# A decoder layer on one Trainium2 core: the first attention round spread into the query projections and the sample attention

## The chip, the core and the metric

The program runs on one core of one Trainium2 chip. The metric is the device time of one execution in microseconds (us), lower is better; runs of the same kernel are told by their median. Five engines work at once, each through its own list of instructions, and wait for each other at semaphores: TensorE (PE in the profile: matmuls and transposes through a matrix of weights; PEld is its weight load), VectorE (DVE), ScalarE (ACT), GpSimd (POOL) and SyncE (SP, which here only issues transfers). TensorE writes its results to eight banks of PSUM, from which DVE and ACT fetch them; everything else lies in SBUF or comes by DMA from device memory.

## What is computed

One layer of a hybrid decoder for 1024 prompt positions and 8 sequences of 4 sample positions (1056 rows of 1024 numbers, all float32). What matters here:

```python
mod = silu(c) @ w_ada + b_ada                    # conditioning, six parts of 1024 columns
sh_a, sc_a, gt_a, sh_f, sc_f, gt_f = split(mod, 6)
h = rms_norm(x) * (1 + sc_a) + sh_a
q, k, v, xl, yl, ga, gr = split(h @ w_in)        # one combined input projection
q, k = rope(q), rope(k)
o_attn = window_attention(q, k, v, sinks)        # prompt: blocks of 128 queries, own and previous block of keys
                                                 # sample: 128 cached keys and 4 new ones
xc = causal_conv(xl)                             # width 4
h_lru = rg_lru(xc)                               # gates: tanh of xc @ block-diagonal weights; a scan over positions
o_lru = h_lru * gelu(yl)
x = x + gt_a * rms_norm((sigmoid(ga) * (o_attn @ w_a) + sigmoid(gr) * (o_lru @ w_l)) @ w_out)
f = hierarchical_moe(rms_norm(x) * (1 + sc_f) + sh_f)   # 32 experts, two per row
y = x + gt_f * rms_norm(f)
```

The first block of 128 prompt queries has no previous block, so that its scores are 128 columns wide; all later blocks have 256. There are 16 heads, worked on in 8 pairs.

## The kernel before

Names: KC = 8, P = 128, GRP = 3 groups of GW = 352 columns, which together are the 1056 rows (TOK). A matmul of full precision here is made of three: each operand is split into a rounded upper part and a lower rest (`hp_up`, `hp_low` for the activations; `wA_up`, `wA_low`, `wB_up`, `wB_low` for two alternating weight tiles). `project` is 24 such matmuls for one group of 352 columns.

The order on each engine is the order in which its block of code is written; there is no planner. The stages that bear on the change, as PE goes through them:

1. First projections and V: the two key chunks, then nine tiles of V. Conditioning pieces are put between (`ada_piece`): two matmuls with 32 columns of weights each (the nine conditioning vectors, padded) and 512 moving columns of a `wlate` tile, into two of the four 32-row strips of a PSUM bank. An even piece fills strips 0 and 1, an odd one strips 2 and 3. SP loads each `wlate` tile (512 KB) once the piece two before it is done.
2. Query projections: the loop `for m in range(2, 10)`, eight chunks of three `project` calls. Around each chunk ACT copies the three results out of PSUM (`keep`), rounds the next weight tile (`round_pair`) and copies the halves of the heads crosswise (`swap`, four copies); DVE makes the lower part of the weights (`split_pair`) and the rotation (`rope`, three passes). PE waits before a `project` until the copy of the same group of the chunk before is done (`proj_kept`). The chunk's result is head pair m - 2 of `oT`.
3. Sample attention: `first_out` projects the first 128 channels of xl into banks 0 to 2, in whole calls and in thirds that fill waits; between stand the scores of the eight sequences, a softmax on DVE and ACT, transposes (`pS`, `pZ`), and the values. It ends with a copy by DVE into `oT` (`s_dve` 12).
4. Round 0, `pe_round(0, True)`: eight units (head pairs) of the first prompt block. A unit is: POOL stages the pair's queries (`qst`), PE makes the scores, DVE scales, masks and takes the maximum (`first`), ACT the exponentials, DVE divides by the sum (`second`), PE transposes (into `pp`'s place in PSUM), ACT copies to `pT`, PE multiplies with the values, ACT copies to `oT`. Unit s's scores stand in step s, its transposes in step s + 1, its values in step s + 2. In each step stands also a `slab`: 32 matmuls of 64 columns for one eighth of the second half of the conditioning. DVE puts the convolution of xl in between (`conv(0, 0)` to `conv(0, 3)`), and the last two steps hold the gate matmuls (`outs(0, 8)`, `outs(0, 9)`: `xc` times `wlg`), which need the finished convolution (`xc_ready`).
5. Rounds 1 to 7 (the same with 256 columns, and the projections of xl and yl of the next channels in every step), the branch projections, then 21 rounds of experts, whose weights are streamed.

## Time and profile before

| | us |
|---|---|
| median of 3 runs | 1675.39 |
| lowest and highest | 1673.97 and 1675.92 |
| the profiled execution | 1669.86 |
| its span in the trace | 1667.6 |
| TensorE busy | 1580.9 (95% of the span) |
| DVE, ACT, POOL busy | 721.5, 638.5, 139.0 |
| granted TensorE clock, mean | 0.987 of full |

The span is that of the instructions in the trace; 2.3 us of the execution lie around it. The profiled execution is one more run of the same kernel, and shorter than the median. Times of rows are counted from the span's start.

### The profile page before, as it was taken

How to read it: one execution, taken by the hardware profiler on the slowest of the kernel's cores; microseconds unless marked ns; L12 is line 12 of the kernel's file. 1: busy time of each engine (PE TensorE's matmuls, PEld its weight loads, DVE VectorE, ACT ScalarE, POOL GpSimd, SP SyncE). 2: the span in 40 equal slices, each digit the busy share in tenths (PEclk: the TensorE clock that was granted, in tenths of full speed). 3: DMA queues.
4: the chain of work that ended last, by engine and by line, in shares of the span. 5: the costliest groups of instructions: out<-in, count | busy, mean ns of one | idle time of the engine just before them, and what ended most of it. 6: DMA issues, size and time to landing. Idle time of an engine off the chain costs nothing. (4 is left out here: it accounts for less than half of the span.)

```text
span 1667.6 us, 27092 instructions
## 1 busy us (share of the span) xinstructions
PE 1580.9 (95%) x11041; PEld 1146.5 (69%) x11041; DVE 721.5 (43%) x1442; ACT 638.5 (38%) x1162; POOL 139.0 (8%) x218
## 2 busy tenths in 40 slices
PE   6999979999999989999999999988998999999997
PEld 2889958888888889999999989762333333333335
DVE  3523456777777664454455456660000000000007
ACT  4526546666676553343444354410110111111113
POOL 0000012122211000000000030000000000000002
PEclk9999999999999999999999999999999999999999
DMA  9451261222222385373447554989999999999998
GB/s 374 162 173 57 89 228 62 81 81 81 81 81 94 134 281 168 127 278 127 156 148 240 189 201 152 349 299 402 417 408 427 426 423 426 401 412 393 410 337 321
DMA packets 98866, 404.20 MB, mean 242 GB/s; under 512 B 13431, under 2 KB 42263, under 8 KB 85800
## 3 DMA queue, kind: packets, MB, share of 16 engines
q1 hardware_dynamic: 88816, 381.28, 59.9%
q0 software_dynamic: 6992, 17.78, 2.8%
q10 hardware_dynamic: 2936, 3.42, 0.6%
q8 instruction: 88, 1.44, 0.4%
q14 instruction: 34, 0.28, 0.0%
HBM read 364.37 MB, written 44.32 MB: 245 GB/s over the span
## 5 line engine op out<-in xcount | busy, mean ns | idle before, releaser
L1239 ACT ACTIVATE wup<-wraw 128x1024 fp32r<-128x1024 f32 x120 | 126.7, 1059 | 266.4 <-PE ps L2115 217.5
L1736 DVE TENSOR_TENSOR wlow<-wraw,wup 128x1024 fp32r<-128x1024 f32 x112 | 136.9, 1224 | 149.7 <-ACT wup L1239 149.3
L2115 PE MATMUL ps<-wg,xT 128*32 128x512 f32 (+2 forms) x1072 | 156.4, 611 | 11.2 <-DMA wg<-w_gate 10.3
L2115 PE MATMUL ps<-wu,xT 128*32 128x512 f32 (+2 forms) x1072 | 150.1, 597 | 5.3 <-DMA wu<-w_up 5.3
L2115 PE MATMUL ps<-wd,aT 128*32 128x512 f32 (+2 forms) x1072 | 148.4, 593 | 5.4 <-DMA wd<-w_down 4.0
L2115 PE MATMUL ps<-h_up,wup 128*128 128x384 f32 (+1 forms) x384 | 125.5, 327 | 3.2 <-DVE wlow L1736 3.2
L2115 PE MATMUL ps<-h_up,wlow 128*128 128x384 f32 (+1 forms) x384 | 124.5, 324 | 0.0
L2115 PE MATMUL ps<-h_low,wup 128*128 128x384 f32 (+1 forms) x384 | 124.1, 323 | 0.0
L2115 PEld LDWEIGHTS ps<-wd,aT 128*32 128x32 f32 (+2 forms) x1072 | 46.7, 117 | 103.7 <-issue 102.0
L2115 PEld LDWEIGHTS ps<-wg,xT 128*32 128x32 f32 (+2 forms) x1072 | 44.6, 119 | 105.5 <-issue 102.3
L2115 PEld LDWEIGHTS ps<-wu,xT 128*32 128x32 f32 (+2 forms) x1072 | 46.1, 117 | 93.9 <-issue 92.0
L2115 PE MATMUL ps<-hp_up,wA_up 128*128 128x352 f32 x312 | 107.0, 343 | 1.1 <-DVE hp_low L1493 1.1
L2115 PE MATMUL ps<-hp_up,wB_up 128*128 128x352 f32 x312 | 106.1, 340 | 1.6 <-ACT gB L1162 1.6
L1187 ACT ACTIVATE pp<-pp,ngm 128x257 f32<-128x257 f32 (+1 forms) x128 | 62.5, 490 | 103.5 <-DVE ngm L1621 103.4
L2115 PE MATMUL ps<-hp_up,wB_low 128*128 128x352 f32 x312 | 100.7, 323 | 0.0
L2115 PE MATMUL ps<-hp_up,wA_low 128*128 128x352 f32 x312 | 100.6, 323 | 0.0
L2115 PE MATMUL ps<-hp_low,wB_up 128*128 128x352 f32 x312 | 100.6, 323 | 0.0
L2115 PE MATMUL ps<-hp_low,wA_up 128*128 128x352 f32 x312 | 100.6, 323 | 0.0
L1429 ACT ACTIVATE aT<-ps 128x512 f32<-128x512 f32 x20 | 11.9, 597 | 231.2 <-PE ps L2615 231.2
L966 POOL COPY qst<-oT 64x128 f32<-64x128 f32 x128 | 69.2, 541 | 267.0 <-ACT oT L1218 262.5
L2057 DVE TENSOR_TENSOR sgm<-sgm,ps 128x512 f32<-128x512 f32 x20 | 13.8, 688 | 167.2 <-ACT sgm L1421 167.2
L2115 PEld LDWEIGHTS ps<-h_up,wup 128*128 128x128 f32 x384 | 72.8, 190 | 4.1 <-issue 3.8
(415 smaller groups left out, 3206.4 us busy)
## 6 DMA issues: line engine op xcount, KB each, us to landing
wg<-w_gate SPq DMA_DIRECT2D x32, 2048.0 KB, 15.6
wu<-w_up SPq DMA_DIRECT2D x32, 2048.0 KB, 15.2
wd<-w_down SPq DMA_DIRECT2D x32, 2048.0 KB, 14.1
wraw<-w_ga SPq DMA_DIRECT2D x24, 512.0 KB, 3.5
wraw<-w_gr SPq DMA_DIRECT2D x24, 512.0 KB, 3.5
wraw<-w_at SPq DMA_DIRECT2D x24, 512.0 KB, 3.5
wraw<-w_lr SPq DMA_DIRECT2D x24, 512.0 KB, 3.5
wraw<-w_out SPq DMA_DIRECT2D x24, 512.0 KB, 3.5
```

The source lines that it names most:

```text
L966: pool.tensor_copy(qst[half, u % 4, a, :], oT[half, u, i * P:(i + 1) * P]).then_inc(u_staged, 1)
L1187: ins = act.activation(pp[:, s % 2, a, c0:], pp[:, s % 2, a, c0:], ACT.Exp, bias=ngm[:, s % 2, a:a + 1], scale=-1.0, accum_out=sme[:, s % ...
L1239: act.activation(wup[n % UP][:, :, :], wraw[n % RAW][:, :, :], ACT.Copy).then_inc(w_rounded, 1)
L1429: act.activation(aT[:, :, :], ps[:, 6, :].rearrange("p (m c) -> p m c", c=P), ACT.Copy).then_inc(a_kept, 1)
L1736: V.tensor_tensor(low_part(n)[:, :, :], wraw[n % RAW][:, :, :], wup[n % UP][:, :, :].bitcast(F32), ALU.subtract).then_inc(w_split, 1)
L2057: V.tensor_tensor(sgm[:, :], sgm[:, :], ps[:, 2, :], ALU.mult).then_inc(ch_moe, 1)
L2115: return pe.matmul(out, lhsT, rhs, start=start, stop=stop, skip_group_check=True)
```

## The change

Round 0 as a stage of its own is gone. Units 0 to 6 go into the query projections: while chunk m is projected, unit m - 4 is transposed after the first group, and after the third group come the scores of unit m - 3 and the values of unit m - 4. Unit 6 is finished between the calls of `first_out`, unit 7 runs inside the sample attention. They use one buffer each of their own (`qst_0`, `pp_0`, `pT_0`) instead of four and two. ACT does a unit's exponentials between the two halves of `swap`; DVE does `first` and `second` between the first pass of the rotation (`rope_begin`) and the other two (`rope_end`). The slabs are replaced by pieces 16 to 31, and all pieces of the query projections, and those in V, now come in pairs (an even and the odd one behind it, back to back): three pairs in V, eleven in the query projections (`ada_slot`). `first_out(2)` is one whole call after the sample scores. The convolution of the first channels stands on DVE behind the sample softmax; the gate matmuls stand at the sample attention's end, right before round 1. SP loads the next xl weights without slabs ahead of them.

```diff
-        def slab_bank(s):
-            return (s - 1) % 3 if s else 7
+        def ada_slot(t):
+            return (10 + t - 1, 10 + t) if t % 2 and t < 22 else ()
...
-            for m in range(2, 10):
-                if m < 4:
-                    for n in (2 * m + 6, 2 * m + 7):
-                        ada_piece(n)
-                sp.wait_ge(proj_done, 3 * m + 3)
-                w, ld = ((wA, ld_wA), (wB, ld_wB))[m % 2]
-                src = I["w_qk"][m + 2] if m < 8 else I[("w_xl", "w_yl")[m - 8]][0]
-                sp.dma_start(w[:, :, :], src).then_inc(ld, 16)
-                if m == 9:
-                    for n in (14, 15):
-                        ada_piece(n)
+            for n in ada_slot(1):
+                ada_piece(n)
+            for t in range(3 * KC):
+                for n in ada_slot(t + 2) if t % 2 else ():
+                    ada_piece(n)
+                if t % 3 == 2:
+                    m = t // 3 + 2
+                    sp.wait_ge(proj_done, 3 * m + 3)
+                    w, ld = ((wA, ld_wA), (wB, ld_wB))[m % 2]
+                    src = I["w_qk"][m + 2] if m < 8 else I[("w_xl", "w_yl")[m - 8]][0]
+                    sp.dma_start(w[:, :, :], src).then_inc(ld, 16)
...
-            slab_half(16)
-            slab_half(17)
-            sp.wait_ge(s_pe, 3)
+            xl_weights(1)
             sp.wait_ge(st_kws, 32)
-            slab_half(18)
-            sp.wait_ge(s_pe, 8)
-            slab_half(19)
             sp.wait_ge(s_dve, 12)
             sp.dma_start(o_dram[:, :, SEQ:TOK], oT[:, :, SEQ:TOK]).then_inc(st_o, 16)
-            xl_weights(1)
-            for n in range(20, N_LATER):
-                slab_half(n)
...
-            pool.wait_ge(rope_done, 10)
+            pool.sem_inc(u_out, 4)
             pool.wait_ge(v_kept, TILES)
+            pool.wait_ge(ld_masks, 16)
+            pool.memset(qst_0[:, :, :], 0.0).then_inc(u_staged, 1)
+            pool.wait_ge(u_staged, 1)
+            for u in range(KC):
+                pool.wait_ge(rope_done, u + 3)
+                ge(pool, u_scores, u)
+                for a in range(2):
+                    half = slice(HD * a, HD * a + HD)
+                    pool.tensor_copy(qst_0[half, a, :], oT[half, u, 0:P]).then_inc(u_staged, 1)
             pool.wait_ge(s_pe, 7)
-            pool.wait_ge(ld_small, 16 * N_SMALL)
-            pool.wait_ge(ld_late, 16 * N_LATE)
-            pool.wait_ge(ld_masks, 16)
             pool.memset(qst[:, :, :, :], 0.0).then_inc(u_staged, 1)
-            pool.wait_ge(u_staged, 1)
-            pool.sem_inc(u_out, 4)
-            for i in range(BLKS):
+            pool.wait_ge(u_staged, 2 * KC + 2)
+            for i in range(1, BLKS):
...
+            def exp_0(u):
+                act.wait_ge(u_negmax, u + 1)
+                for a in range(2):
+                    ins = act.activation(pp_0[:, a, :], pp_0[:, a, :], ACT.Exp, bias=ngm[:, u % 2, a:a + 1], scale=-1.0,
+                                         accum_out=sme[:, u % 2, a:a + 1])
+                ins.then_inc(u_exp, 1)
+            def keep_turned_0(u):
+                act.wait_ge(u_turned, u + 3)
+                act.activation(pT_0[:, :, :], ps[:, 3 if u == 7 else 6, 0:2 * P].rearrange("p (a q) -> p a q", a=2), ACT.Copy).then_inc((u_kept, u_kept_a)[u % 2], 1)
+            def keep_out_0(u):
+                act.wait_ge(u_pv, u + 3)
+                act.activation(oT[:, u, 0:P], ps[:, 7, 0:P], ACT.Copy).then_inc(u_out, 1)
...
                     if g == 0:
+                        if m >= 4:
+                            keep_turned_0(m - 4)
                         round_pair((m + 1) % 2, (m + 1) // 2 + 1)
-                swap(m, oT[:, m - 2, :])
-            def store_mod(g):
-                act.dma_start(mod_dram[g].rearrange("j r n -> (j r) n"), modq[:, g, :]).then_inc(st_mod, 16)
+                swap(m, oT[:, m - 2, :], 0)
+                if m >= 3:
+                    exp_0(m - 3)
+                swap(m, oT[:, m - 2, :], 1)
+                if m >= 4:
+                    keep_out_0(m - 4)
+                if m == 6:
+                    store_mod(0)
...
+            store_mod(1)
+            keep_turned_0(6)
+            act.wait_ge(rope_done, 10)
+            keep_xl_0(0)
+            keep_xl_0(1)
+            keep_out_0(6)
...
+            exp_0(7)
...
+                if hf == 0:
+                    keep_xl_0(2)
+            keep_turned_0(7)
+            act.wait_ge(st_kws, 32)
+            round_pair(1, 6)
             act.wait_ge(s_dve, 12)
...
+            keep_out_0(7)
+            round_pair(0, 7)
+            for s in (KC, KC + 1):
+                keep_outs(0, s, [o for o, part in halves_at(s)])
...
+            def first_0(n):
+                dve.wait_ge(u_scores, n + 1)
+                V.tensor_copy(pp_0[:, :, P:P + 1].rearrange("p a k -> p (a k)"), nsink[:, 2 * n:2 * n + 2])
+                for a in range(2):
+                    ins = V.tensor_tensor_reduce(pp_0[:, a, 0:P], ps[:, 4 if n == 7 else 3, a * P:(a + 1) * P],
+                                                 masks[:, P:2 * P], -SCALE,
+                                                 nsink[:, 2 * n + a:2 * n + a + 1], ALU.add, ALU.min, ngm[:, n % 2, a:a + 1])
+                ins.then_inc(u_negmax, 1)
+            def second_0(n):
+                dve.wait_ge(u_exp, n + 3)
+                u(V.reciprocal(rcp[:, n % 2, :], sme[:, n % 2, :]))
+                V.tensor_scalar(pp_0[:, 0, 0:P], pp_0[:, 0, 0:P], rcp[:, n % 2, 0:1], None, ALU.mult)
+                V.tensor_scalar(pp_0[:, 1, 0:P], pp_0[:, 1, 0:P], rcp[:, n % 2, 1:2], None, ALU.mult).then_inc(u_norm, 1)
...
+                if m in (5, 9):
+                    g = m // 4 - 1
+                    dve.wait_ge(ada_done, PIECES + N_LATER_1 * (g + 1))
+                    c(add_bias(g))
+                    scale_mod(g)
+                rope_begin(m, oT[:, m - 2, :])
+                if m >= 3:
+                    first_0(m - 3)
+                    second_0(m - 3)
+                rope_end(m, oT[:, m - 2, :])
...
+            first_0(7)
...
-                    dve.wait_ge(ada_done, PIECES + N_SLAB)
-                    c(add_bias(0))
-            scale_mod(0)
-            dve.wait_ge(s_pe, 8)
-            for p in range(2):
-                ins = V.tensor_copy(oT[:, 4 * p:4 * p + 4, SEQ:TOK].rearrange("p j (b t) -> p b j t", b=NB),
-                                    ps[:, 6, P * p:P * (p + 1)].rearrange("p (b j t) -> p b j t", b=NB, j=4))
-            ins.then_inc(s_dve, 1)
...
-            dve_round(0, True)
-            dve.wait_ge(ada_kept, PIECES + KC + 1)
-            c(add_bias(1))
-            scale_mod(1)
+            for j in range(3):
+                conv(0, j)
+            dve.wait_ge(s_pe, 8)
+            for p in range(2):
+                ins = V.tensor_copy(oT[:, 4 * p:4 * p + 4, SEQ:TOK].rearrange("p j (b t) -> p b j t", b=NB),
+                                    ps[:, 6, P * p:P * (p + 1)].rearrange("p (b j t) -> p b j t", b=NB, j=4))
+            ins.then_inc(s_dve, 1)
+            conv(0, 3)
+            split_pair(1, 6)
+            split_pair(0, 7)
+            dve.wait_ge(st_kws, 32)
+            dve.wait_ge(s_dve, 12)
...
-                if t in (3, 5, 7):
-                    ada_piece(3 + t // 2)
+                if t in (2, 5, 8):
+                    for n in (2 * (t // 3) + 4, 2 * (t // 3) + 5):
+                        ada_piece(n)
+            def scores_0(u):
+                pe.wait_ge(u_staged, 2 * u + 3)
+                for a in range(2):
+                    ins = mm(ps[:, 4 if u == 7 else 3, a * P:(a + 1) * P], qst_0[:, a, :], kT[:, u // 4, P:2 * P], True, True)
+                ins.then_inc(u_scores, 1)
+            def turn_0(u):
+                pe.wait_ge(u_norm, u + 1)
+                for a in range(2):
+                    ins = pe.transpose(ps[:, 3 if u == 7 else 6, a * P:(a + 1) * P], pp_0[:, a, 0:P], ident[:, :])
+                ins.then_inc(u_turned, 1)
+            def values_0(u):
+                pe.wait_ge((u_kept, u_kept_a)[u % 2], u // 2 + 2)
+                pe.wait_ge(u_out, u + 4)
+                for a in range(2):
+                    v0 = u // 4 * P + HD * a
+                    ins = mm(ps[HD * a:HD * a + HD, 7, 0:P], vtok[:, 1, v0:v0 + HD], pT_0[:, a, :], True, True)
+                ins.then_inc(u_pv, 1)
+            pe.sem_inc(u_turned, 2)
+            pe.sem_inc(u_pv, 2)
...
-                    if (m, g) < (3, 2):
-                        ada_piece(7 + 3 * (m - 2) + g)
+                    if g == 0 and m >= 4:
+                        turn_0(m - 4)
+                    if g == 2 and m >= 3:
+                        scores_0(m - 3)
+                    if g == 2 and m >= 4:
+                        values_0(m - 4)
+                    for n in ada_slot(3 * (m - 2) + g):
+                        ada_piece(n)
...
-            ada_piece(12)
-            ada_piece(13)
-            for o in range(2):
-                first_out(o).then_inc(proj_done, 1)
+            first_out(0).then_inc(proj_done, 1)
+            turn_0(6)
+            first_out(1).then_inc(proj_done, 1)
+            values_0(6)
...
-            ada_piece(14)
-            ada_piece(15)
-            first_out(2, range(0, 2))
+            scores_0(7)
+            first_out(2).then_inc(proj_done, 1)
+            pe.wait_ge(u_out, 4 + 7)
...
-            first_out(2, range(2, 4))
+            pe.wait_ge(s_act, 3)
+            turn_0(7)
...
-            first_out(2, range(4, KC)).then_inc(proj_done, 1)
...
+            values_0(7)
+            for s in (KC, KC + 1):
+                outs(0, s)
...
-            pe_round(0, True)
```

PE in the query projections, at the border of chunks 5 and 6 (`wB` is chunk 5's weight tile, `wA` chunk 6's). Before, one `project` runs into the next:

```order
L2115 MATMUL ps<-hp_low,wB_up_105 128x352
L2115 MATMUL ps<-hp_up,wB_low 128x352
L2115 MATMUL ps<-hp_up,wA_up_98 128x352
L2115 MATMUL ps<-hp_low,wA_up_98 128x352
L2115 MATMUL ps<-hp_up,wA_low 128x352
```

Now (`qst_119`, `pT_120` and `pp_121` are `qst_0`, `pT_0` and `pp_0`; the transposes stand behind the next chunk's first group):

```order
L2175 MATMUL ps<-hp_up,wB_low 128x352
L2175 MATMUL ps<-kT,qst_119 128x128 x2
L2175 MATMUL ps<-pT_120,vtok 64x128 x2
L2175 MATMUL ps<-wlate_96,cE 32x512 x2
L2175 MATMUL ps<-wlate_97,cE 32x512 x2
L2175 MATMUL ps<-hp_up,wA_up_98 128x352
...
L2175 MATMUL ps<-hp_up,wA_low 128x352
L2291 MATMUL ps<-ident,pp_121 128x128 x2
L2175 MATMUL ps<-hp_up,wA_up_98 128x352
```

Scores, values and a pair of pieces have moved between the two chunks, transposes between two groups.

PE from the sample attention's transposes on. Before (the third call of `first_out` comes in parts between these rows; the last rows are the first steps of round 0):

```order
L2274 MATMUL ps<-ident,pS 128x128 x4
L2278 MATMUL ps<-ident,pZ 32x128 x4
L2115 MATMUL ps<-hp_up,wA_up_98 128x352
...
L2115 MATMUL ps<-pTn,vtok 64x128 x4
L2115 MATMUL ps<-pTs,vc 64x16 x32
...
L2115 MATMUL ps<-kT,qst 128x128 x2
L2115 MATMUL ps<-wslab_100,cE 32x64 x16
L2115 MATMUL ps<-wslab_101,cE 32x64 x16
```

Now (the last rows but one are the gate matmuls and round 1's first scores):

```order
L2367 MATMUL ps<-ident,pS 128x128 x4
L2371 MATMUL ps<-ident,pZ 32x128 x4
L2291 MATMUL ps<-ident,pp_121 128x128 x2
L2175 MATMUL ps<-pTn,vtok 64x128 x4
L2175 MATMUL ps<-pTs,vc 64x16 x32
L2175 MATMUL ps<-pT_120,vtok 64x128 x2
L2175 MATMUL ps<-xc,wlg 128x352 x6
L2175 MATMUL ps<-kT,qst 128x256 x2
L2175 MATMUL ps<-hp_up,wA_up_99 128x352
```

Nothing of `first_out` is left between the transposes and the values, and round 1 follows the gate matmuls at once.

DVE behind the sample softmax. Before, the copy into `oT` follows and then round 0's units, with the convolution between them:

```order
L1593 COPY pZ<-pS 128x4x4
L1548 TENSOR_TENSOR modq<-ps,badaq 128x512
L1592 TENSOR_TENSOR pS<-pS,rcs 128x528
L1593 COPY pZ<-pS 128x4x4
L1551 SCALAR_TENSOR_TENSOR modq<-modq,addc,gainq 128x512
L1600 COPY oT<-ps 128x8x4x4 x2
L1608 MEMSET xlp 128x3
L1619 COPY pp<-nsink 128x2
```

Now:

```order
L1663 COPY pZ<-pS 128x4x4
L1694 COPY lcur<-lvec 128x8
L1695 TENSOR_SCALAR xc<-xlp,lcur 128x1024
L1696 TENSOR_SCALAR xc<-xls,lcur 128x32
L1699 SCALAR_TENSOR_TENSOR xc<-xlp,lcur,xc 128x1024
...
L1771 COPY oT<-ps 128x8x4x4 x2
L1699 SCALAR_TENSOR_TENSOR xc<-xlp,lcur,xc 128x1024
L1700 SCALAR_TENSOR_TENSOR xc<-xls,lcur,xc 128x32
L1703 COPY tail<-xlp 128x3
L1704 COPY tail<-xls 128x24
L1518 TENSOR_TENSOR wB_low<-wB,wB_up_102 128x1024
L1518 TENSOR_TENSOR wA_low<-wA,wA_up_99 128x1024
```

The whole convolution now stands in one block, with the copy into `oT` before its last step and both weight splits behind it.

## Rows read from the trace of the kernel before

**Rows 1.** The page: busy us, share of the span and instructions of each engine.

```profile
PE 1580.9 (95%) x11041; PEld 1146.5 (69%) x11041; DVE 721.5 (43%) x1442; ACT 638.5 (38%) x1162; POOL 139.0 (8%) x218
```

**Rows 2.** Busy us by stretch: PE, PEld, DVE, ACT, POOL, clock, DMA share, GB/s.

```profile
97.90:196.30 98.40, 98.40 (x603) 92.88 (x602) 35.68 (x29) 49.81 (x60) 0.00 (x0) 1.00 0.24 79
...
220.90:258.60 37.70, 27.71 (x605) 19.16 (x604) 20.31 (x80) 17.58 (x67) 8.47 (x16) 0.86 0.56 195
...
300.00:700.00 400.00, 389.25 (x2444) 355.64 (x2443) 270.33 (x629) 235.21 (x495) 51.90 (x90) 1.00 0.35 122
...
1060.00:1640.00 580.00, 550.40 (x4083) 223.46 (x4082) 90.33 (x190) 90.09 (x155) 44.80 (x47) 0.98 0.97 396
```

**Rows 3.** Timeline of PE, round 0 and the first scores of round 1.

```profile
234.73 1.10 PE L2115 MATMUL ps<-wslab,cE 128*32 128x64 f32 x64
235.76 0.44 PE L2333 MATMUL ps<-ident,pp 128*128 128x128 f32 x2
...
236.50 0.71 PE L2115 MATMUL ps<-kT,qst 128*128 128x128 f32 x4
...
251.21 0.69 PE L2333 MATMUL ps<-ident,pp 128*128 128x128 f32 x2 [2.72 <-DVE pp L1632]
...
252.45 3.89 PE L2115 MATMUL ps<-xc,wlg 128*128 128x352 f32 x6
...
258.62 1.03 PE L2115 MATMUL ps<-kT,qst 128*128 128x256 f32 x4
```

**Rows 4.** Busy us by stretch, all instructions, columns as in the second group.

```profile
251.20:256.30 5.10, 5.09 (x14) 2.47 (x14) 2.53 (x3) 1.77 (x4) 2.88 (x4) 0.50 0.00 0
```

**Rows 5.** Timeline of PE, query projections: start, us, instruction; idle before it in brackets.

```profile
106.96 1.05 PE L2115 MATMUL ps<-wlate,cE 128*32 128x512 f32 x4
...
111.99 1.05 PE L2115 MATMUL ps<-wlate,cE 128*32 128x512 f32 x4
...
196.26 1.06 PE L2115 MATMUL ps<-wlate,cE 128*32 128x512 f32 x8
```

**Rows 6.** Timeline of ACT, the last two query chunks.

```profile
184.83 0.47 ACT L1080 ACTIVATE oT<-ps 128x352 f32<-128x352 f32 x1 [3.39 <-PE ps L2115]
185.33 4.37 ACT L1088 ACTIVATE turned<-oT 32x1056 f32<-32x1056 f32 x4
...
196.37 0.46 ACT L1080 ACTIVATE oT<-ps 128x352 f32<-128x352 f32 x1 [3.38 <-PE ps L2115]
```

**Rows 7.** Timeline of DVE: a unit's first step, and what follows its last.

```profile
237.00 0.16 DVE L1619 COPY pp<-nsink 128x2 f32<-128x2 f32 x1
...
239.23 1.34 DVE L1643 SCALAR_TENSOR_TENSOR xc<-xlp,lcur,xc 128x1024 f32<-128x1024 f32 x1
```

**Rows 8.** Timeline of PE, sample attention.

```profile
205.05 0.23 PE L2115 MATMUL ps<-mask_s,identb 128*128 128x132 bf16 x1
...
209.23 1.06 PE L2115 MATMUL ps<-wlate,cE 128*32 128x512 f32 x8
...
212.74 0.66 PE L2274 MATMUL ps<-ident,pS 128*128 128x128 f32 x4 [1.29 <-DVE pZ L1593]
...
214.28 0.66 PE L2274 MATMUL ps<-ident,pS 128*128 128x128 f32 x4 [0.45 <-DVE pZ L1593]
...
216.27 0.65 PE L2115 MATMUL ps<-pTn,vtok 32*64 32x128 f32 x8
...
218.82 0.43 PE L2115 MATMUL ps<-hp_up,wA_up 128*128 128x352 f32 x1
```

**Rows 9.** Timeline of ACT, sample attention.

```profile
213.43 0.60 ACT L1132 ACTIVATE pTs<-ps 128x512 f32<-128x512 f32 x1 [2.14 <-PE ps L2274]
```

**Rows 10.** Busy us by stretch, instructions on tile xc alone: PE, PEld, DVE, ACT.

```profile
234.40:249.00 14.60, 0.00 (x0) 0.00 (x0) 5.82 (x8) 0.00 (x0) 1.00 0.58 213
```

**Rows 11.** Tile qst on POOL up to 260 us: ns min/median/max, first and last start.

```profile
L966 POOL COPY qst<-oT x24: 282/288/1392, 216.7 to 257.5; 64x128 f32<-64x128 f32 x24
```

**Rows 12.** Tile wlate: all 16 transfers of 512 KB, from issue to landing.

```profile
DMA to landing us min/median/max: 3.1/5.0/8.0
```

More of the change, by code:

```diff
@@ L1146, in keep_outs @@
                     act.wait_ge(lru_done, i)
-                if s == KC and not (isinstance(i, int) and i == 0):
+                if s == KC and i:
                     act.wait_ge(lru_in, i)
@@ L1179, in lru_step, with act_round @@
                     act.activation(gC[:, :], gC[:, :], ACT.Tanh, scale=GELU_C).then_inc(y_tanh, 1)
-            def act_round(i, first=False):
-                c0 = P if first else 0
+            def act_round(i):
                 for s in range(KC + 2):
@@ L1220, in act_round @@
                         keep_outs(i, s, [o for o, part in halves_at(s) if part])
-                        if not first:
-                            lru_step(i, s)
+                        lru_step(i, s)
             def round_source(q, g, raw, up):
@@ L1547, in add_bias @@
             def add_bias(g):
-                return V.tensor_tensor(modq[:, g, :], modq[:, g, :] if g else ps[:, 4, :], badaq[:, g, :], ALU.add)
+                return V.tensor_tensor(modq[:, g, :], ps[:, 4 + g, :], badaq[:, g, :], ALU.add)
             def scale_mod(g):
@@ L1686, in lru_step, with dve_round @@
                     V.scalar_tensor_tensor(h, gC[:, :], 0.5, h, ALU.mult, ALU.mult).then_inc(lru_done, 1)
-            def dve_round(i, begin=False):
+            def dve_round(i):
                 for s in range(KC + 2):
@@ L1693, in dve_round @@
                         l(V.tensor_copy(xls[:, :, 0:XPAD], stc[:, bass.ds(i, 1), :, :].rearrange("p a b t -> p (a b) t")))
-                    if not begin and s < KC:
+                    if s < KC:
                         lru_step(i, s)
-                    if not begin and 4 <= s < KC:
+                    if 4 <= s < KC:
                         conv(i, s - 4)
@@ L1699, in dve_round @@
                         second(i, s)
-                    if begin and 3 <= s < 7:
-                        conv(i, s - 3)
                     if s == 1 and i >= 2:
                         split_pair(1, 5 + i)
-                    if s == 3 and i == 0:
-                        split_pair(1, 6)
-                    if s == (7 if begin else 6) and i + 1 < KC:
+                    if s == 6 and i + 1 < KC:
                         split_pair(0, 7 + i)
@@ L1709, in dve_round @@
                         split_pair(1, 5 + KC)
-                    if not begin and s >= KC:
+                    if s >= KC:
                         lru_step(i, s)
-                    if not begin and s == 3:
+                    if s == 3:
                         lru_step(i, "scan")
-            dve_round(0, True)
-            dve.wait_ge(ada_kept, PIECES + KC + 1)
-            c(add_bias(1))
-            scale_mod(1)
+            for j in range(3):
[10 more added lines that the diff above has]
+            dve.wait_ge(s_dve, 12)
             for i in range(1, BLKS):
@@ L2330, in pe_round @@
                         for a in range(2):
-                            for hf in blocks:
+                            for hf in range(2):
                                 q = 2 * a + hf
```

144 lines of the change are left out of this document (60 added, 84 removed).

## The prediction

> **What bounds the kernel now.** The page's busy times come first: TensorE is busy for 95% of the span (PEld is its own weight load), no other engine for half of it [rows 1]. That is an average, so the second view is busy time by stretch [rows 2]. In the query projections PE is busy for 98.40 of 98.40 us, while DVE has work for 35.68, ACT for 49.81 and POOL for none: PE is the bound there and the others have room. In round 0 PE is busy for only 27.71 of 37.70 us, at a mean clock of 0.86, and DVE, ACT and POOL are not full either: the units' chain of steps and the slabs' transfers bound it, not an engine. From 300 to 700 us PE is busy again for 389 of 400, and in the expert stage (1060 to 1640) the DMA engines are at 0.97 and 396 GB/s. Nothing there counts from the start of the program: the expert weights begin at semaphores that PE's last steps raise. What the front loses or gains therefore reaches the end in full.
>
> The timeline of round 0 shows how its time goes [rows 3]. A step is a slab (1.03 us to the next start), transposes and values (0.74 together) and scores (0.71). The longest wait is the 2.72 us before 251.21, for DVE. Behind it the granted clock is 0.50 for 5.10 us [rows 4], the lower of TensorE's two levels (1.2 GHz); PE had been idle before it fell. So the first three gate matmuls took 3.89 us.
>
> **The change, part by part.** I add up what the query projections get longer by, and then what the stretch from their end (196.26, where the last chunk's work ends and a pair of pieces begins [rows 5]) to round 1's first scores (258.62 [rows 3]) gets shorter by. It is 62.4 us long now.
>
> *Query projections, longer.* Two copies of the same group in neighbouring chunks lie 11.54 us apart [rows 6], three projections, so one is 3.85. Two single pieces with a projection between them start 5.03 apart [rows 5]: a piece costs 1.18, of which 0.13 is the break beyond its 1.05. A pair takes 1.06 in the same view, as four strips run side by side, so I take 1.19. Five singles go and eleven pairs come: 13.1 - 5.9 = +7.2. Six scores at 0.71, +4.3. Five times transposes and values at 0.74 and once transposes at 0.44 [rows 3], +4.1. The six transposes break a running projection, 6 x 0.13 = +0.8; scores and values stand where a break is counted already or where their busy time has it in. For the breaks my bounds are 0 and 0.25 each, over 12 of them from -0.8 to +2.2. Together **+16.4**. V has three pairs for three singles: no change.
>
> What lies beside this costs nothing as long as it is hidden. A chunk lasts about 15 us then. Per chunk ACT gets four more instructions, at most 0.6 us each by its larger copy in [rows 9], on top of half of its time; DVE at most 2.23 (a unit's first instruction to the end of its last, ACT's exponentials included [rows 7]); POOL two copies. The weight tiles are rounded and split on the same two engines, by the order of their work some 5 us before PE needs them. If the cover were gone, up to 4.6 us would be paid in each of seven chunks, 32 us.
>
> *From the query projections to round 1, after.* Times from the projections' end. Scores of unit 6 and values of unit 5, 1.1; first call of `first_out` to 4.95; transposes of unit 6 to 5.45; second call to 9.3; values of unit 6 to 9.65. The sample scores take 4.18 (205.05 to 209.23 [rows 8]), to 13.85; scores of unit 7 to 14.65; the whole third call to 18.5. The softmax is no later than that for the first transposes: they began 7.69 after the sample scores [rows 8], which is 17.35 now; the second four 9.23 after, 18.9. DVE's steps for unit 7 replace the conditioning's additions between them. Two sets of transposes at about 0.9 (an estimate: 0.66 for the first four, the others behind them) end at 20.3. ACT's first copy begins 0.7 behind the first of them [rows 9, 8], at 19.2; four copies of some 0.5 net and, in their middle, the third group of xl (0.5, as the copy in [rows 6]) run to 21.7. PE does unit 7's transposes and waits about 1.0 us. The sample values take 2.55 (216.27 to 218.82 [rows 8]), to 24.3, unit 7's values to 24.7.
>
> The convolution is what comes last. It cannot start before ACT has copied the third group of xl, at 20.7, though its data are projected at 18.5 and DVE is free at 19. Its eight passes take 5.82 us [rows 10]; the copy into `oT` and the small copies add about 1.2 (an estimate from the 0.16 of a small copy in [rows 7]). It ends at 27.7: PE is idle for 3.0 us. After a gap of 2.72 the clock was low for 5.10 us, so I count it low here too: three gate matmuls at 3.85, then 1.25 us more at half speed and 1.3 at full, 6.4 in all, and round 1 begins at 34.1. Both weight splits on DVE (1.2 each, an estimate from the convolution's passes) end near 30, before PE asks for them. This stretch goes from 62.4 to 34.1, **-28.3**.
>
> *Sum.* 16.4 - 28.3 = -11.9: 1669.86 of the profiled execution becomes 1658.0. That execution is 5.5 us below the median; taken off the median, 1675.39 - 11.9 = **1663.5**. A check from the other side: idle time before is 9.99 in round 0 [rows 2] and 1.74 in the sample attention [rows 8], after 4.0, so -7.7; eight slabs -8.2; pieces, 11 pairs for five singles and two pairs, +5.0; breaks of the transposes +0.8; the lower clock about -2 (0.14 of 37.70 is 5.3 us of clock in round 0, part of it in idle time; after, 2.6 as counted above). That gives -12.1.
>
> *A rule weighed against the trace.* Beside the convolution POOL now clears `qst` and stages round 1's first four units, eight copies. A copy there takes 0.288 us at the median and 1.392 at the longest [rows 11]; the pass of DVE was 1.34 long [rows 7]. So in round 0, where the same two meet, it was POOL that waited a pass. My sum takes that: the convolution pays nothing. The Trainium skill, SBUF — State Buffer, "Who interferes with whom", says that a DVE instruction with two SBUF inputs and a GpSimd instruction that reads SBUF exclude each other for a whole instruction, and that whichever issues first holds the other off. By that rule DVE could be the one held off here, and the sum would be -11.0 to -9.6; the maximum in the row agrees with such an exclusion but shows POOL on the losing side.
>
> **The rivals.**
> 1. *Transposes that come too early.* PE reaches a unit's transposes 1.1 + 3.85 = 4.95 us after the previous projection, 6.1 where a pair stands between. By then ACT must have copied the group (0.57 [rows 6]), half of `swap` (2.19, to 2.76) and the unit must be through DVE, ACT and DVE again, 2.23 in [rows 7], 5.0 at the worst. For: the margin is nothing at the worst. Against: DVE's first step runs beside `swap`, so that 4.3 is likelier. Each us beyond 4.95 costs three us over the three chunks without a pair, and beyond 6.1 six. One or two us late give -9 to -3: 1666 to 1672.
> 2. *The convolution is held off by POOL.* Three passes waiting a copy each, or all eight copies ahead of them: 0.9 to 2.3 us, 1664 to 1666.
> 3. *The clock stays up* in the last gap. Then the gate matmuls take 3.8 instead of 6.4: 1661. Against it stands [rows 4].
> 4. *Pairs land late, and the kernel gets slower.* Each slot needs 1 MB that SP can only ask for when the slot before is done, about 9.9 us earlier (two projections, a unit's steps, a pair). Landing took 3.1 to 8.0 us for 512 KB [rows 12], the 8.0 among other loads; the DMA share is 0.24 in this stage [rows 2], which speaks against it. Every us beyond 9.9 costs 11. From a landing of 11.0 on the gain is gone; at 11.5 the kernel takes about 1681.
> 5. *The change does not do what it says*: a later stage waits for something else and gives the gain back, 1675. For it: the expert stage is bound by DMA; against: its loads are released by PE's steps.
>
> **How the numbers follow.** My forecast 0.64, rival 1 0.12, rival 2 0.10, rival 3 0.05, rival 4 0.05, rival 5 0.04. The forecast's own range, from the breaks, is 1662 to 1666. The range of 1660 to 1670 takes in most of rivals 1 to 3. A measurement of this kernel can tell about 0.2%, 3.4 us, from no change. Faster by more than that are the forecast, rivals 2 and 3 and nearly all of rival 1: 0.90. Within it: rival 5 and the rest of 1, 0.05. Slower: rival 4, 0.05.
>
> **What the new profile would show.** Right: PE busy without idle in the query projections, which end 16 us later, with no wait for `wlate` or for DVE at the transposes; from there to round 1's first scores 34 us; in it one wait of about 1 us for ACT's copies, one of about 3 us for DVE's convolution, and a granted clock of 0.50 behind it; round 1 and the experts as before, all earlier by 12. Wrong: idle time before the transposes inside the projections, or before `wlate` matmuls; a convolution longer than 7 us or one that starts later than 21 us after the projections' end; or a span of the later stages that has grown.

## The result, and the profile after

The changed kernel took 1658.55 us (median of 4 runs, 1658.1 to 1659.49), the kernel before 1674.68 beside it (4 runs, 1669.45 to 1675.92). The ratio is 0.9911, 95% interval 0.9893 to 0.9929: 14.9 us less. The direction is as forecast; the time lies 1.45 us below the range's lower end and 4.95 below the forecast. The profiled execution took 1659.49 us, with a span of 1657.2.

The page's first part, after; it answers to [rows 1]:

```profile
PE 1577.0 (95%) x10593; PEld 1144.2 (69%) x10593; DVE 723.1 (44%) x1442; ACT 637.5 (38%) x1154; POOL 141.4 (9%) x219
```

The shares say nothing of the change; the stretches do. Busy time by stretch, after (columns as in [rows 2]): the query projections, from there to round 1's first scores, and the gate matmuls alone.

```profile
98.06:210.03 111.97, 111.97 (x724) 99.41 (x721) 46.69 (x81) 57.19 (x94) 7.98 (x15) 1.00 0.47 151
210.03:244.80 34.77, 29.90 (x270) 23.25 (x269) 21.92 (x58) 18.73 (x50) 6.77 (x11) 0.85 0.26 77
238.15:244.80 6.65, 6.65 (x12) 3.96 (x13) 2.12 (x2) 2.62 (x5) 0.00 (x0) 0.54 0.02 3
```

PE has no idle time in the 111.97 us. Before, the query projections were 98.27 long (97.99 to 196.26 [rows 5]) and the rest 62.36 (to 258.62 [rows 3]). So the one is 13.7 longer and the other 27.6 shorter, 13.9 us in all between these two executions.

PE at the border of two chunks and behind the next group, after (answers to [rows 5] and to the steps in [rows 3]):

```profile
138.21 0.61 PE L2175 MATMUL ps<-kT,qst 128*128 128x128 f32 x4
138.75 0.44 PE L2175 MATMUL ps<-pT,vtok 128*64 128x128 f32 x4
139.12 0.43 PE L2175 MATMUL ps<-hp_up,wB_up 128*128 128x352 f32 x1
...
143.07 0.38 PE L2291 MATMUL ps<-ident,pp 128*128 128x128 f32 x2
143.38 1.06 PE L2175 MATMUL ps<-wlate,cE 128*32 128x512 f32 x8
144.37 0.43 PE L2175 MATMUL ps<-hp_up,wB_up 128*128 128x352 f32 x1
...
158.04 0.38 PE L2291 MATMUL ps<-ident,pp 128*128 128x128 f32 x2
158.18 0.41 PE L2175 MATMUL ps<-hp_up,wA_up 128*128 128x352 f32 x1
162.19 1.06 PE L2175 MATMUL ps<-wlate,cE 128*32 128x512 f32 x8
```

From start to start, scores cost 0.54, values 0.37, transposes 0.31 and the pair 0.99, with a break of about 0.1 before the projection goes on: nothing waits between them. Where no pair stands behind the transposes (158.04), the projection starts 0.14 later and takes 4.01 in place of 3.85: 0.30 in all.

PE from the sample scores to round 1, after (answers to [rows 8] and the end of [rows 3]):

```profile
219.75 0.22 PE L2175 MATMUL ps<-mask_s,identb 128*128 128x132 bf16 x1 [0.27 <-issue]
...
230.07 0.44 PE L2291 MATMUL ps<-ident,pp 128*128 128x128 f32 x2
231.43 0.65 PE L2175 MATMUL ps<-pTn,vtok 32*64 32x128 f32 x8 [0.92 <-ACT pTn L1176]
...
233.90 0.57 PE L2175 MATMUL ps<-pT,vtok 128*64 128x128 f32 x4
238.15 2.10 PE L2175 MATMUL ps<-xc,wlg 128*128 128x352 f32 x3 [3.68 <-DVE tail L1704]
...
244.80 1.03 PE L2175 MATMUL ps<-kT,qst 128*128 128x256 f32 x4
```

Two longer waits are left: 0.92 us for ACT's copies and 3.68 for the convolution. Behind the second the granted clock is 0.54, the lower of the two levels (1.2 GHz) for nearly all of it, and the twelve gate matmuls (three in the row shown) take 6.65 us.

DVE, then POOL, in the same place, after:

```profile
230.45 0.81 DVE L1694 COPY lcur<-lvec 128x8 f32<-128x8 f32 x1 [1.68 <-ACT xls L1157]
231.30 0.83 DVE L1695 TENSOR_SCALAR xc<-xlp,lcur 128x1024 f32<-128x1024 f32 x1
...
237.84 0.16 DVE L1704 COPY tail<-xls 128x24 f32<-128x24 f32 x1
```

```profile
230.29 0.95 POOL L954 MEMSET qst<- 128x1024 f32 x1 [10.99 <-PE ps L2371]
231.31 4.25 POOL L961 COPY qst<-oT 64x128 f32<-64x128 f32 x6
```

The convolution waits for ACT's copy of xl, as foreseen. Its first small copy is 0.81 us long, beside POOL's clearing. From this copy's start to the end of the last it takes 7.55 us, more than the 7 that I had named as a sign of being wrong.

The weight tiles of the pieces, after (answers to [rows 12]):

```profile
DMA to landing us min/median/max: 3.8/4.7/7.7
```

### The profile page after: what moved, and what is told of

Its sections match the earlier page's. It is cut to its first block and busy times, and to the rows that moved or that the text cites. A ratio compares the mean times of both kernels' runs of the same rounds, so it can differ in the third digit from the quotient of the medians.

```text
span 1657.2 us, 26165 instructions
## 1 busy us (share of the span) xinstructions
PE 1577.0 (95%) x10593; PEld 1144.2 (69%) x10593; DVE 723.1 (44%) x1442; ACT 637.5 (38%) x1154; POOL 141.4 (9%) x219
## 5 line engine op out<-in xcount | busy, mean ns | idle before, releaser
L2175 PE MATMUL ps<-wd,aT 128*32 128x512 f32 (+2 forms) x1072 | 151.9, 600 | 6.9 <-DMA wd<-w_down 6.2
L1462 ACT ACTIVATE aT<-ps 128x512 f32<-128x512 f32 x20 | 11.9, 597 | 229.5 <-PE ps L2687 229.5
L1229 ACT ACTIVATE pp<-pp,ngm 128x257 f32<-128x257 f32 x112 | 56.2, 504 | 84.6 <-DVE ngm L1677 84.5
L961 POOL COPY qst<-oT 64x128 f32<-64x128 f32 x112 | 63.1, 563 | 244.2 <-ACT oT L1251 239.4
```

Source lines behind the costliest of these rows:

```text
L961: pool.tensor_copy(qst[half, u % 4, a, :], oT[half, u, i * P:(i + 1) * P]).then_inc(u_staged, 1)
L1229: ins = act.activation(pp[:, s % 2, a, :], pp[:, s % 2, a, :], ACT.Exp, bias=ngm[:, s % 2, a:a + 1], scale=-1.0, accum_out=sme[:, s % 2, a ...
L1462: act.activation(aT[:, :, :], ps[:, 6, :].rearrange("p (m c) -> p m c", c=P), ACT.Copy).then_inc(a_kept, 1)
L2175: return pe.matmul(out, lhsT, rhs, start=start, stop=stop, skip_group_check=True)
```

## The experiments

The table has the lengths of stages in every profile taken but that of before_thin_slabs, counted between first starts in PE's timeline: of the query projections, of the sample scores, of round 1's first projection, of the branch products and of the experts' first matmul. "Experts and tail" runs to the end of the span.

| profile of | query proj. begin at | query proj. | sample attention to round 1 | rounds 1 to 7 | branch | experts and tail |
|---|---|---|---|---|---|---|
| before | 97.99 | 107.06 | 54.25 | 322.57 | 535.78 | 549.95 |
| before_again | 96.76 | 107.06 | 52.55 | 322.63 | 535.58 | 550.22 |
| before_look | 99.46 | 107.06 | 55.39 | 322.56 | 535.41 | 551.22 |
| before_pairs | 97.10 | 104.72 | 55.78 | 322.54 | 535.41 | 550.65 |
| after | 98.06 | 121.69 | 25.73 | 322.17 | 535.29 | 554.26 |
| after_again | 98.39 | 121.82 | 25.65 | 322.28 | 536.59 | 552.27 |
| singles | 96.68 | 133.97 | 25.05 | 322.19 | 535.09 | 553.72 |
| exp_late | 100.44 | 133.87 | 24.42 | 322.30 | 534.42 | 551.55 |
| pool_late | 100.90 | 121.82 | 24.66 | 322.20 | 534.98 | 553.24 |
| conv_early | 98.24 | 121.69 | 23.39 | 322.21 | 534.09 | 551.98 |
| fill_scores | 98.29 | 121.69 | 21.76 | 321.49 | 534.91 | 551.76 |
| both | 99.80 | 121.69 | 20.63 | 321.42 | 536.08 | 549.58 |
| both_copy | 96.59 | 122.39 | 20.84 | 321.76 | 535.28 | 553.04 |

**Both kernels again (before_again, after_again).**

> The kernel before, unchanged, timed against itself. Theory A (the step that failed is the base: the profiled execution of 1669.86 is what this kernel takes beside the changed one, and the median of 1675.39 comes from other conditions): 1669 to 1671 here, ratio 1.000. Theory B (the median is right and the profiled execution was an uncommon one): 1674 to 1676, ratio 1.000. The second profile also shows whether the beginning (up to the first query projection, 97.90 us in the first profile) and the expert stage (1117.65 to the last matmul, 542.3 us) repeat to within 1 us.

> The changed kernel, unchanged. Theory A: 1658 to 1659.5 and a ratio of 0.9930 to 0.9935, that is 11 to 12 us less, as the sum of -11.9 had it. Theory B: the same time with a ratio near 0.9905, 16 us less. In the profile, by both: 111.97 us of query projections and 34.8 us from their end to round 1's first scores, within 0.3 us.

The kernel before took 1671.95 against itself (11 runs, 1667.04 to 1676.93) and 1673.29 (15 runs, 1669.35 to 1675.93), ratio 0.9997 (0.9986 to 1.0009). The changed kernel took 1653.98 (5 runs, 1653.16 to 1659.29), ratio 0.9897 (0.9882 to 0.9912), 17 us less. So theory A fails: the ratio is not that of a sum of -11.9. Theory B's ratio of 0.9905 lies in the interval, but its base of 1674 to 1676 fails: executions of the kernel before are spread over 10 us, and 1675.39 lies in the upper part. The profiled one of 1669.86 lies in the lower. The changed kernel is spread too: three of its five executions took 1653.2 to 1654.0, the profiled one and another 1658.8 and 1659.3.

**One more look at before (before_look).**

> The kernel before, unchanged, for one more profile. The time between the start of the sample scores and round 1's first projection was 54.25 and 52.55 us in its two profiles, 25.73 and 25.65 in those of the changed kernel. If round 0 is the part that differs between executions of the kernel before (its slabs come by DMA, its clock falls behind waits), it lies outside 52.5 to 54.3 here or another wait is its longest; if it is the beginning or the experts, those differ by more than 1 us.

It took 1673.29 us. The column "sample attention to round 1" is the finding: from the sample scores to round 1 the kernel before took 52.55, 54.25, 55.39 and 55.78 us, the changed one 25.73 and 25.65. The beginning differs by about as much (96.76 to 99.46 us). PE's waits in before_look, between 206 and 262 us (in total, times, longest):

```profile
PE ps L2115 <- DMA wslab<-w_ada: 5.2, 5, 3.4
PE ps L2333 <- DVE pp L1632: 4.0, 3, 2.7
```

In before_again the same view has 1.9 us for slabs. Transfers of slabs that land at other times are a part of what varies.

**Pairs alone (before_pairs).**

> The kernel before with four of its five single pieces in the query projections in two pairs; the slabs and round 0 stay. If a pair costs what a single does (1.10 and 1.11 us in the runs so far), the query projections get 2.2 us shorter (98.3 to 96.1), and the kernel 1670 to 1671, 2 us less than before. Rival: the second piece of a pair is not yet loaded, waits show at the weight tiles' matmuls, and nothing is gained. Its profile is also a further look at the beginning, round 0 and the experts of the kernel before: by the theory that the profiled executions of before were lucky ones, one of them is longer here by 1 to 3 us than in the two profiles so far (beginning 50.2, sample attention's start to the end of the first gate matmuls 52.6 and 54.3, experts 542.3); by its rival all three repeat within 0.5.

```diff
-                    if (m, g) < (3, 2):
-                        ada_piece(7 + 3 * (m - 2) + g)
+                    for n in {(2, 0): (7,), (2, 2): (8, 9), (3, 1): (10, 11)}.get((m, g), ()):
+                        ada_piece(n)
```

1669.02 us, ratio 0.9982 (0.9969 to 0.9996). The query projections are 2.34 shorter: four singles cost two pairs and 2.34 more, so a single costs 1.18, as summed, if a pair costs 1.19, and 1.14 if it costs 1.10. The time is in line with that, 2.6 below the median beside it.

**Pieces one by one (singles).**

> The changed kernel with the 22 pieces of the query projections one by one, one behind each projection, instead of in eleven pairs. The sum has 1.18 for a single and 1.19 for a pair, the changed kernel's trace 1.10 for a pair: 26.0 for 12.1, so that the query projections last 13.9 us longer (125.9 us), and the kernel 1671 or so, which takes back nearly the whole gain. Rival: the pair's gain is only the number of matmuls in a row, and a single costs less than 1.18 where units stand beside it: 8 to 10 us.

```diff
-                    for n in ada_slot(3 * (m - 2) + g):
-                        ada_piece(n)
+                    t = 3 * (m - 2) + g
+                    if 1 <= t <= 22:
+                        ada_piece(9 + t)
```

1668.57 us (12 runs), ratio 0.9981 (0.9968 to 0.9994). The query projections are 12.28 us longer, between the two expectations. Eleven pieces that lay beside others now stand alone and cost 12.28, so one costs 1.12, about what a pair costs. Without the pairs most of the gain is gone.

**Round 0 with thin slabs (before_thin_slabs).** With another conditioning, rows go to other experts, so that the total (1747.29 us) says nothing; only round 0 is read.

> The kernel before with a quarter of each slab: one of four steps of its sum and a quarter of its weights are left out (24 of 32 matmuls a slab, 0.77 us, 6.2 us in all, and three quarters of its 4 MB). If round 0 is bound by its slabs and their transfers, it gets shorter by 6.2 plus the 3.5 us of waits for slabs: 28 us instead of 37.7 and 36.0, and the kernel 9 to 10 us faster. If the units' chain of steps binds it (PE to DVE to ACT to DVE to PE), the waits only move to the transposes and it gets 2 to 4 us shorter.

```diff
-                    for k in range(4):
+                    for k in range(1):
...
-                sp.dma_start(wslab[n % 4][:, :, :, :], I["w_ada2"][n // 2 - KC, n % 2])
+                sp.dma_start(wslab[n % 4][:, 0:1, :, :], I["w_ada2"][n // 2 - KC, n % 2][:, 0:1])
```

From the sample scores to round 1 it took 50.78 us, 1.8 to 5.0 less than the kernel before, although 6.2 us of matmuls and most of the transfers are gone. PE in round 0:

```profile
237.38 0.43 PE L2115 MATMUL ps<-wslab,cE 128*32 128x64 f32 x16
239.75 0.69 PE L2333 MATMUL ps<-ident,pp 128*128 128x128 f32 x2 [1.93 <-DVE pp L1632]
...
251.57 0.69 PE L2333 MATMUL ps<-ident,pp 128*128 128x128 f32 x2 [2.46 <-DVE pp L1632]
```

From the end of the first of these two waits to the end of the second, then the same stretch in the kernel before (columns as in [rows 2]):

```profile
239.75:251.57 11.82, 7.62 (x59) 4.47 (x59) 8.66 (x33) 5.21 (x22) 3.71 (x7) 0.50 0.02 5
239.37:251.21 11.84, 5.98 (x155) 4.16 (x155) 8.68 (x33) 5.22 (x22) 3.72 (x7) 0.94 0.31 116
```

The stretch is as long with 59 matmuls at the lower clock as with 155 at nearly the full one, and DVE's work is the same: there the units' chain over DVE and ACT, with the convolution on DVE, sets the pace. For the rest of round 0 the run does not show what bounds it, as two things changed at once. PE lost work, and its mean granted clock over the round fell to 0.67, from 0.87 before:

```profile
222.53:258.78 36.25, 28.03 (x232) 17.93 (x233) 20.84 (x83) 17.21 (x67) 8.90 (x18) 0.67 0.23 66
218.90:258.62 39.72, 29.73 (x617) 21.16 (x617) 20.86 (x83) 17.60 (x67) 8.92 (x18) 0.87 0.56 191
```

So a shorter conditioning there gave little; how much of it the clock took back is not known.

**The chain's price (exp_late).**

> The changed kernel with ACT's exponentials of a unit behind both halves of the swap instead of between them, so that every unit's chain in the query projections ends 2.17 us later. In the changed kernel's trace DVE's last step of a unit ends 0.37 us before PE's transposes where no pair stands between and 1.0 to 1.4 where one does. If rival 1's price is right, the transposes now wait 1.8 us in the chunks of units 1, 3, 5 and 6 and 0.8 to 1.2 in those of units 0, 2 and 4: 9 to 11 us in all, 1664 to 1667 and a ratio of 0.995. Rival: DVE's first pass is later too and each wait adds to the next chunk (a chain that feeds itself): more than 15 us. If the chain had more room than it seems: under 5 us.

```diff
                 swap(m, oT[:, m - 2, :], 0)
+                swap(m, oT[:, m - 2, :], 1)
                 if m >= 3:
                     exp_0(m - 3)
-                swap(m, oT[:, m - 2, :], 1)
```

PE's waits in the query projections and the first calls of `first_out`:

```profile
PE ps L2291 <- DVE pp L1616: 9.5, 7, 1.7
```

The waits are as foreseen. The projections are 12.18 longer, 2.7 more than the waits. About 1.7 of that is the clock: behind the second wait it was 0.51 from 150.25 to 153.75, and behind the other six it stayed at 1.00. The time is 1668.99, ratio 0.9979 (0.9966 to 0.9992): above what I expected. Rival 1 was a real danger: 2.17 us of delay on ACT costs most of the gain.

**The wait in front of the gate matmuls (fill_scores, conv_early, pool_late).**

> The changed kernel with the first two scores of round 1 (1.03 us each) in front of the gate matmuls, so that they lie in TensorE's wait for the convolution. Theory C (the low clock behind the wait follows from the wait's length): the wait falls from 3.68 to about 1.6 us, round 1's later steps begin 2.1 us earlier, and if the clock stays at 1.00 the gate matmuls take 3.8 instead of 6.65 us as well: 5 us less than the changed kernel, 1653.5. Theory D (the clock falls whatever the wait): 2 us less, 1656.5. Rival: POOL's staging of the second unit is late, so that scores wait for it and nothing is gained.

```diff
             values_0(7)
+            scores(1, 0)
+            scores(1, 1)
             for s in (KC, KC + 1):
                 outs(0, s)
...
                     if s < KC:
+                        if i > 1 or s > 1:
+                            scores(i, s)
```

```profile
234.48 3.67 PE L2175 MATMUL ps<-kT,qst 128*128 128x256 f32 x8
238.38 3.79 PE L2175 MATMUL ps<-xc,wlg 128*128 128x352 f32 x12 [0.23 <-DVE tail L1704]
```

1650.82 us, ratio 0.9872 (0.9857 to 0.9887), 3.2 below the changed kernel of the same group, though the two intervals overlap; in the profile the stretch is 3.97 shorter. The wait is 0.23, and the gate matmuls run at the full clock. But the scores take 3.67 us at a clock of 0.54, behind the 0.92 us wait and the sample values. Neither theory has it: the low clock came earlier, and cost 1.6.

> The changed kernel with ACT's copy of the third group of xl ahead of the copies of the sample transposes instead of between them. If the convolution waits only for this copy, it starts at 228.9 instead of 230.45 us in the changed kernel's times, ends 1.5 us earlier, and TensorE's wait falls from 3.68 to about 2.1 us: 1.5 us less than the changed kernel if the clock still falls behind the wait, up to 4 if it does not. Rival: the copy delays the sample attention's chain on ACT by its 0.5 us, and the values come later; then 0.5 us more or nothing.

```diff
             exp_0(7)
+            keep_xl_0(2)
             for hf in range(2):
...
-                if hf == 0:
-                    keep_xl_0(2)
```

```profile
229.26 0.17 DVE L1693 COPY lcur<-lvec 128x8 f32<-128x8 f32 x1 [0.30 <-ACT xls L1157]
229.47 0.81 DVE L1694 TENSOR_SCALAR xc<-xlp,lcur 128x1024 f32<-128x1024 f32 x1
230.32 1.14 DVE L1695 TENSOR_SCALAR xc<-xls,lcur 128x32 f32<-128x32 f32 x1
```

1655.61 us, ratio 0.9905 (0.989 to 0.992): by time alone not told from the changed kernel. In the profile the stretch is 2.34 shorter. The convolution starts 1.4 earlier, counted from the sample scores, and the clock falls for less long (gate matmuls 5.44). The 0.17 of the small copy and the 1.14 of the next (0.30 in the changed kernel) show that POOL's clearing moved on to another victim.

> The changed kernel with POOL's clearing of the staging buffer and the staging of round 1's units held until the convolution is done. If POOL's 0.95 us clearing is what makes DVE's small copy ahead of the convolution 0.81 instead of 0.17 us long, that copy is 0.17 here, the convolution ends 0.65 us earlier and the wait in front of the gate matmuls is 3.0 us; if POOL's copies also hold the passes off, more. If rival 2 is wrong, the passes and the copy stay as they are. Time: 0 to 1 us less than the changed kernel, since round 1's first unit is staged 2.5 us before its scores.

```diff
             pool.wait_ge(s_pe, 7)
+            pool.wait_ge(xc_ready, 2)
             pool.memset(qst[:, :, :, :], 0.0).then_inc(u_staged, 1)
```

```profile
233.42 0.17 DVE L1695 COPY lcur<-lvec 128x8 f32<-128x8 f32 x1 [1.68 <-ACT xls L1158]
233.63 0.81 DVE L1696 TENSOR_SCALAR xc<-xlp,lcur 128x1024 f32<-128x1024 f32 x1
234.48 0.30 DVE L1697 TENSOR_SCALAR xc<-xls,lcur 128x32 f32<-128x32 f32 x1
234.81 1.28 DVE L1700 SCALAR_TENSOR_TENSOR xc<-xlp,lcur,xc 128x1024 f32<-128x1024 f32 x1
```

1654.27 us, ratio 0.9891 (0.9872 to 0.991). The small copy is 0.17, the passes are as long as beside POOL's copies, and the stretch is 1.1 shorter. So POOL's clearing held DVE off for 0.64 us, and its copies did not.

**Together (both, both_copy).**

> The two edits together: round 1's first two scores ahead of the gate matmuls, and ACT's copy of the third group of xl ahead of the copies of the transposes. Each alone moved round 1's project work 3.9 and 2.4 us ahead of the changed kernel's in the profile. If both take from one wait, the wait (0.23 us left with the first alone) is gone and the second can give 1 us at most, for the convolution then ends before the scores do: 1649.5 to 1651. If the low clock at the scores (3.67 us for 2.06 us of work) goes as well: 1 to 1.5 us more.

> The kernel with both edits (round 1's first scores ahead of the gate matmuls, the copy of xl's third group ahead of the copies of the transposes), and DVE's copy of the sample result into oT behind the convolution's last step instead of ahead of it. The wait left in front of the gate matmuls (1.18 us there) falls by the copy's 0.4 us if the convolution is all that they wait for, and the time by as much, 1650.5 to 1651: less than the timing can tell, so that the profile decides. Rival: what waits for the copy (the store of the sample result, ACT's further steps) becomes late and nothing is gained.

`both` joins the edits of fill_scores and conv_early. `both_copy` also moves one step on DVE:

```diff
-            for j in range(3):
+            for j in range(4):
                 conv(0, j)
             dve.wait_ge(s_pe, 8)
...
-            conv(0, 3)
```

PE in `both`, then in `both_copy`:

```profile
235.59 1.99 PE L2174 MATMUL ps<-kT,qst 128*128 128x256 f32 x8
238.76 3.79 PE L2174 MATMUL ps<-xc,wlg 128*128 128x352 f32 x12 [1.18 <-DVE tail L1703]
```

```profile
233.33 3.37 PE L2173 MATMUL ps<-kT,qst 128*128 128x256 f32 x8
236.53 3.71 PE L2173 MATMUL ps<-xc,wlg 128*128 128x352 f32 x12
```

1651.2 us, ratio 0.9879 (0.9857 to 0.99), and 1650.84, ratio 0.9871 (0.9853 to 0.9889). Both lie clear of the kernel before. Against the changed kernel their intervals overlap with at least one of its two, and the profile speaks for them: 20.63 and 20.84 us from the sample scores to round 1, in place of 25.7. Against fill_scores neither can be told apart. In `both` the scores ran at the full clock and the gate matmuls waited 1.18 us behind them, where I had expected no wait; in `both_copy` they ran slowly and the wait was gone. So the second expectation, 0.4 us, stays open.

## Why the prediction was wrong

The mechanism and the places were right; the base and two terms of the sum were off.

1. **The step that failed first: "taken off the median, 1675.39 - 11.9".** I took the 5.5 us between the profiled execution and the median as something that stays. It does not: the changed kernel's two profiled executions, 1659.49 and 1658.84, lie 0.94 and 4.86 above the medians of their groups. The executions of the kernel before are spread from 1667 to 1679, and four later groups of them have medians of 1673.29, 1672.02, 1672.68 and 1671.57, on average 1672.4, 3.0 below the base. The table shows two sources of the spread: the beginning (96.6 to 101.6 us over both kernels, and 98.6 on average with each, before_thin_slabs' 101.62 counted) and round 0's waits, 52.6 to 55.8. The changed kernel has no round 0, and both its profiles have 25.7; its nine executions still lie between 1653.16 and 1659.49.
2. **Query projections, +16.4 foreseen, +13.7 measured.** A pair costs 1.19 between two projections, as summed (two pairs with two projections between them start 8.88 apart), but 1.10 behind a unit's matmuls, where six of eleven stand: -0.5. Scores cost 0.54 and not 0.71 (6, -1.0), values with transposes 0.68 and not 0.74, transposes alone 0.31 and not 0.44 (together -0.4), and the break of the projection, +0.8 in the sum, lies within the 0.31 or within the pair's 1.10 (-0.8). That is the 2.7. I had taken busy times of rows for the distance to the next row, and in [rows 3] every row overlaps the next.
3. **From there to round 1, -28.3 foreseen, -27.6 measured.** Nearly every time stands: sample scores at 9.72 (9.65 foreseen), the wait for ACT's copies 0.92 (1.0), the convolution's start at 20.4 (20.7) and end at 28.0 (27.7), the wait 3.68 (3.0), the low clock, round 1 at 34.8 (34.1). Against the average of before's four profiles (before_pairs counted), this stretch gains 0.2 more.

Points 2 and 3 make the sum -13.9 in place of -11.9, which is 2.0 of the 4.95 us. Taken off the same base it would have given 1661.5, within the range. The other 3.0 is as much as the base lies above the later groups, but that it is the base alone is not shown. Beside the changed kernel the kernel before took 1674.68 (three of these four runs are those of the base), and the timed ratios mean falls of 14.9 and 17 us, not 13.9. Between the two profiled executions the fall was 10.37, as experts and tail were 4.3 longer in the second. That the corrected sum and the later base together meet 1658.55 is in part luck.

The rivals. 1 did not occur, but by little (its 0.57 for ACT's copy is 0.47 in [rows 6]): DVE ended 0.37 us ahead of the transposes in the chunks without a pair, and exp_late showed the price. 2 is half right: DVE was held off, by the clearing and not by the copies, for 0.64 of the 0.9 to 2.3 us. By the rule that I weighed (the Trainium skill, SBUF — State Buffer, "Who interferes with whom") the engine that issues first holds the other off, and it names copies among the DVE operations that can take the shared ports. The trace agrees: POOL's clearing began 0.16 us before DVE's copy, and the copy ended when the clearing did. My wording had only reads on POOL's side in it. 3 did not occur here. 4 did not occur: transfers landed in 7.7 us at most, below the 9.9. 5 can't be excluded: experts and tail took 549.95 to 551.22 in before's four profiles and 549.58 to 554.26 in those of the changed kernel and its variants; in the profiled execution this stage had grown by 4.3, one of the signs of being wrong that I had named.

Where the gain comes from: the units' chain set the pace in 11.8 us of round 0 at least, and a quarter of the conditioning's work there made it only 1.8 to 5.0 shorter (before_thin_slabs). Moving the units to where PE is full freed that time, and the pairs keep the price of the pieces low there (singles: 12.28 us more).

**Open.** The profiles find 14 us in the front and 0.3 in the rounds, less up to 4 in the experts; the timed ratio of the second group means 17 (14.7 to 19.7). The executions that were only timed leave no trace, and where they gain the other 1 to 3 us is not known.

## What to carry to other kernels

Price a moved instruction by the distance from its start to the next one's start in a full stretch, not by its row's duration. Read the spread of the runs before choosing a base: one profile and the median of three can lie on different sides of it, and a stage that waits for transfers adds a spread of its own. Two conditioning pieces for different strips of a bank cost what one costs if they stand back to back (1.1 to 1.2 us here for either), and a chain of several engines can be hidden where one engine is full; read its margin at the place with the least room.

## What the runs showed of the hardware

The granted clock did not follow the length of the wait ahead. Behind 3.68, 3.10 and 3.14 us it was 0.54, 0.66 and 0.57 over the gate matmuls. In fill_scores and both_copy the scores ran at 0.54 and 0.56 behind a wait of 0.92 or 0.52 and the sample values with their 16 columns; in `both`, the same order with a wait of 0.52, at 1.00. And in before_again the same wait for DVE ahead of the last transposes as in [rows 3], 2.18 us long, left the gate matmuls at 1.00, where 2.72 had been followed by 0.50 for 5.10 us [rows 4]. In exp_late one of four waits of 1.7 us in otherwise full projections was followed by 0.51 for 3.50 us, the other three by 1.00.
